# Cross attention of two token tiles: both score products first, two softmaxes interleaved

**Profiler page.** How to read it: one execution, slowest core, us unless ns; L and a number is a source line. 1 busy time by engine, 2 the same in 40 slices (tenths; PEclk the granted TensorE clock), 3 DMA queues, 4 the chain that set the end, 5 groups by cost and what they waited for, 6 DMA issues and landing times.

```text
span 3433.3 us, 43348 instructions
## 1 busy us (share of the span) xinstructions
PE 3316.6 (97%) x18535; PEld 2869.7 (84%) x18535; DVE 2009.0 (59%) x1568; ACT 1350.4 (39%) x887; POOL 0.2 (0%) x4
## 2 busy tenths in 40 slices
PE   8999999999989999999999989899999999999997
PEld 8988788887868888888878878789987888888886
DVE  6455556757666666664565675674445544445545
ACT  4333555433325444443333342343333444444332
POOL 0000000000000000000000000000000000000000
PEclk9999999999999999999999999999999999999999
DMA  7644455678425555565654445564545455555553
GB/s 264 207 145 154 168 184 209 220 247 296 167 92 196 189 183 188 185 208 190 215 176 157 165 144 179 177 208 161 170 160 184 158 183 185 195 195 185 196 194 124
DMA packets 309360, 635.58 MB, mean 185 GB/s; under 512 B 10825, under 2 KB 16757, under 8 KB 307061
## 3 DMA queue, kind: packets, MB, share of 16 engines
q1 hardware_dynamic: 296016, 587.50, 50.7%
q10 hardware_dynamic: 13220, 46.25, 3.7%
HBM read 618.51 MB, written 15.20 MB: 185 GB/s over the span
## 4 chain that ended last, share of the span: by engine, by line
PE 88%; DVE 7%; ACT 2%; issue 1%; DMA 1%; SPq 0%; ACTq 0%; DVEq 0%
PE ps L924 42%; PE ps L909 19%; PE ps L919 13%; PE ps L911 10%; PE ps L975 4%; DVE wlo L1332 1%; PE ps L979 1%; ACT whi L556 1%; DVE l_a L1385 1%; DVE tok L1504 1%; DVE tok L1509 1%; DMA wraw<-in_w_in 0%; DVE l_b L1385 0%; DVE m_t L1385 0%; DVE bst L1478 0%
## 5 line engine op out<-in xcount | busy, mean ns | idle before, releaser
L1332 DVE TENSOR_TENSOR wlo<-wraw,whi 128x2048 fp32r<-128x2048 f32 x549 | 1244.5, 2279 | 831.7 <-ACT whi L556 822.8
L556 ACT ACTIVATE whi<-wraw 128x2048 fp32r<-128x2048 f32 x549 | 1039.8, 1905 | 1462.1 <-PE ps L924 676.5
L909 PE MATMUL ps<-act_hl,whi 128*128 128x512 f32 x2816 | 979.4, 393 | 0.0
L911 PE MATMUL ps<-act_hl,wlo 128*128 128x256 f32 x2816 | 785.3, 279 | 0.0
L924 PE MATMUL ps<-whi,act_hl 128*128 128x512 f32 x2176 | 678.3, 393 | 7.8 <-DVE wlo L1332 7.8
L909 PEld LDWEIGHTS ps<-act_hl,whi 128*128 128x128 f32 x2816 | 528.4, 188 | 119.6 <-DVE act_hl L1385 0.3
L911 PEld LDWEIGHTS ps<-act_hl,wlo 128*128 128x128 f32 x2816 | 531.5, 189 | 0.0
L924 PEld LDWEIGHTS ps<-whi,act_hl 128*128 128x128 f32 x2176 | 408.1, 189 | 94.3 <-issue 5.5
L919 PE MATMUL ps<-act_hl,whi 128*128 128x256 f32 (+1 forms) x2400 | 441.9, 287 | 17.3 <-DVE wlo L1332 14.1
L924 PE MATMUL ps<-wlo,act_hl 128*128 128x512 f32 x1088 | 425.0, 391 | 0.0
L919 PEld LDWEIGHTS ps<-act_hl,whi 128*128 128x128 f32 (+1 forms) x2400 | 377.9, 193 | 21.1 <-issue 14.5
(11 more groups left out here) (295 smaller groups left out, 2415.8 us busy)
## 6 DMA issues: line engine op xcount, KB each, us to landing
wraw<-in_w_in SPq DMA_DIRECT2D x156, 1024.0 KB, 5.4
wraw<-in_w SPq DMA_DIRECT2D x132, 1024.0 KB, 5.2
wraw<-in_ffn_in SPq DMA_DIRECT2D x88, 1024.0 KB, 5.0
wraw<-in_ffn_out SPq DMA_DIRECT2D x44, 1024.0 KB, 5.1
wraw<-in_w_branch SPq DMA_DIRECT2D x16, 1024.0 KB, 5.1
wraw<-in_w_mix_out SPq DMA_DIRECT2D x16, 1024.0 KB, 5.6
wraw<-in_w_out SPq DMA_DIRECT2D x16, 1024.0 KB, 6.5
wraw<-in_xk SPq DMA_DIRECT2D x16, 1024.0 KB, 5.2
```

What stands on the lines that cost most here:

```text
L556: act.activation(whi[:, slot, k, c], wraw[:, slot, k, c], ACT.Copy).then_inc(hi_done, 1)
L909: pe.matmul(o, whi[:, slot, k, c:c + P], hi[:, kc, :, :], start=first, stop=False, skip_group_check=True)
L911: ins = pe.matmul(o[:, 0:T], wlo[:, slot, k, c:c + P], hi[:, kc, 0, :], start=False, stop=stop, skip_group_check=True)
L1332: dve.tensor_tensor(wlo[:, slot, k, c], wraw[:, slot, k, c], whi[:, slot, k, c].bitcast(F32), ALU.subtract).then_inc(lo_done, 1)
```

**Old kernel.**

| what | value |
|---|---|
| time before, median of 3 | 3431.28 us (3427.66 to 3432.61) |
| the profiled execution: its time, its span | 3435.08 us, 3433.3 us |
| TensorE matmul busy (PE) | 3316.6 us, 97% of the span |
| TensorE weight load busy (PEld) | 2869.7 us, 84% |
| VectorE busy (DVE) | 2009.0 us, 59% |
| ScalarE busy (ACT) | 1350.4 us, 39% |
| chain that ended last | PE 88%, DVE 7%, ACT 2% |
| mean granted TensorE clock | 0.988 |

**Computes.**

```python
def first_block(x, mem, ...):
    mem_n = layer_norm(mem, mem_ln_g, mem_ln_b)
    ...
        x = layer_norm(DEEPNORM_ALPHA * x + mixed, ln_mix_g[l], ln_mix_b[l])

        xa = cross_attention(x, mem_n, xattn_q[l], xattn_k[l], xattn_v[l], xattn_o[l])
        x = layer_norm(DEEPNORM_ALPHA * x + xa, ln_x_g[l], ln_x_b[l])

        ff = conv_ffn(x, ffn_in[l], ffn_conv_w[l], ffn_conv_b[l], ffn_out[l])
```

**Change tried.** The score products of both tiles are issued first, into two PSUM areas, and each tile has its own `x_s`. The fillers behind the scores (8 for the first tile, 7 for the second) become 5 behind both. ScalarE does both Exps before it copies any turned probabilities. VectorE takes the second tile's maximum ahead of the first tile's sum, and the second tile's subtraction behind the first tile's multiplication; the rounding of the last weight unit (`lo_to(ahead[0])`) moves behind the second tile's multiplication. The two tiles' answers have PSUM areas of their own, and each is split when it arrives.

```diff
@@ -269,7 +269,7 @@
         x_q = place("x_q", Y1, [P, 4, T])
         x_k = place("x_k", Y1 + 4 * KB, [P, 4, T])
         x_v = place("x_v", Y1 + 8 * KB, [P, NT, MIX])
-        x_s = place("x_s", Y1 + 12 * KB, [P, 4, T])
+        x_s = [place(f"x_s{t}", at, [P, 4, T]) for t, at in enumerate((Y1 + 12 * KB, Y1 + 20 * KB))]
         x_pt = place("x_pt", Y1 + 16 * KB, [P, NT, 4 * P])
 
         x2_s = place("x2_s", Y1 + 12 * KB, [P, 2, T])
@@ -776,7 +776,8 @@
             gains_for("x2")
             hi(4)
             for qt in range(NT):
-                mapping((x_s[:, :, :], x_s[:, :, :], ACT.Exp))
+                mapping((x_s[qt][:, :, :], x_s[qt][:, :, :], ACT.Exp))
+            for qt in range(NT):
                 for kt in range(NT):
                     save_turned(x_pt[:, kt, :], ps[:, PT_:PT_ + 512])
             hi(4)
@@ -1181,17 +1182,21 @@
             column(first_of="x1", turning=("x1", EARLY))
             saved()
             pe.wait_ge(kv_in, 32)
+            scores = (PC, 0)
+            answers = (PO, PC)
             for qt in range(NT):
                 for j in range(4):
-                    x = mm(ps[:, PC + j * T:PC + j * T + T], x_q[:, j, qt * P:qt * P + P], x_k[:, j, :], True, True)
+                    o = scores[qt] + j * T
+                    x = mm(ps[:, o:o + T], x_q[:, j, qt * P:qt * P + P], x_k[:, j, :], True, True)
                 x.then_inc(result_ready, 1)
-                stay_warm(0, 8 - qt)
+            stay_warm(1024, 5)
+            for qt in range(NT):
                 pe.wait_ge(left_ready, w.at("left"))
-                turn_probs(x_s, 4, T)
+                turn_probs(x_s[qt], 4, T)
                 for j in range(4):
                     for kt in range(NT):
-                        x = mm(ps[:, PO + j * P:PO + j * P + P], x_v[:, kt, j * P:j * P + P],
-                               x_pt[:, kt, j * P:j * P + P], j + kt == 0, kt == 1)
+                        o = answers[qt] + j * P
+                        x = mm(ps[:, o:o + P], x_v[:, kt, j * P:j * P + P], x_pt[:, kt, j * P:j * P + P], j + kt == 0, kt == 1)
                 x.then_inc(result_ready, 1)
             pe.wait_ge(operand, after("xa"))
             for cb in range(NB):
@@ -1827,12 +1832,34 @@
             lo_to(151)
             kept(copy(x_q[:, :, :], four(arrived(4))))
             ahead[0] = 152
+            top = [st[:, 4 * t:4 * t + 4] for t in range(NT)]
+            total = [st[:, 16 + 4 * t:20 + 4 * t] for t in range(NT)]
+            scores = [four(ps[:, at:at + 1024]) for at in (PC, 0)]
+
+            def below_top(t):
+                tt(x_s[t][:, :, :], scores[t], wide(top[t], T), ALU.subtract).then_inc(shifted, 1)
+
+            def shares(t):
+                dve.wait_ge(mapped, w.at("mapped"))
+                link(dve.tensor_reduce(total[t], x_s[t][:, :, :], AX, ALU.add))
+                link(dve.reciprocal(total[t], total[t]))
+                to_pe(tt(x_s[t][:, :, :], x_s[t][:, :, :], wide(total[t], T), ALU.mult))
+
+            from_pe()
+            link(dve.tensor_reduce(top[0], scores[0], AX, ALU.max))
+            below_top(0)
+            from_pe()
+            link(dve.tensor_reduce(top[1], scores[1], AX, ALU.max))
+            shares(0)
+            below_top(1)
+            lo_to(ahead[0] - 1)
+            shares(1)
+            lo_to(ahead[0])
             for qt in range(NT):
                 from_pe()
-                softmax(x_s[:, :, :], 4, T, src=four(ps[:, PC:PC + 1024]))
-                from_pe()
+                o = (PO, PC)[qt]
                 at = (slice(None), slice(0, 4), slice(qt * P, qt * P + P))
-                split(alt_h[at], alt_l[at], four(ps[:, PO:PO + 512]), "xa" if qt else None)
+                split(alt_h[at], alt_l[at], four(ps[:, o:o + 512]), "xa" if qt else None)
             residuals(tok, (1, 1, 1, 1), 155)
             dve.sem_inc(conv_done, 1)
             w.at("conv")
```

**Forecast.** No engine is full there; a dependent chain through VectorE, ScalarE and TensorE bounds it, then TensorE. Reordering gives 7.0 us, part of two clock gains of some 1.8 each brings 8.3 in all: 3423.0 us, range 3417.5 to 3427.5.

**After the run.** New time over old: 0.9978, so close to no change.

| | before | after |
|---|---|---|
| time, median of 13 runs | 3430.99 us (3427.66 to 3435.53) | 3424.02 us (3418.58 to 3427.27) |
| ratio, with its 95% interval | | 0.9978 (0.9970 to 0.9987) |
| span of the profiled execution | 3433.3 us | 3422.2 us |
| first maximum to first projection matmul | 30.00 us | 23.08 us |
| the four projection blocks | 23.77 us | 23.83 us |

The account below looks back on a forecast made before the run.

Parts of the forecast that it names:

- the step that failed: Second answers or projection's head may run at full clock, each worth some 1.8 us; part counted on, 8.3 us in all.
- The prediction let the second tile start when the first answers were done: Old chain before the output projection: second tile's part starts only at 969.68 us, when the first tile's answers are done.
- The sum of the order of steps: First maximum to first projection matmul: old durations in new order, half clock throughout, start the projection near 977.3 us, 7.0 earlier.
- A gain ahead of TensorE's work reaches the end: Behind the chain TensorE bounds the work, so a gain in the chain should reach the kernel's end nearly whole.
- the 0.2% that the forecast named: Whole kernel's time: faster by over 0.2% given 0.72, within 0.2% 0.23, slower 0.05.
- The first tile's copies waited behind the second Exp: ScalarE works in order, so copies of the first tile's turned halves follow the second Exp, delayed by nearly 2 us.
- The way to a slower end: Fewer fillers leave three of four projection blocks at half clock: 14 us lost, 3437 us; slower given 0.05.

**Why the prediction was right, and the step that failed.**

**The main cause.** The output projection of the first cross attention waits for a chain of small steps that passes between VectorE, ScalarE and TensorE, once for each of two token tiles. Run one after the other, these took 30.00 us from the first maximum to the first projection matmul; with the second tile's softmax put into the waits of the first they take 23.08 us, and the kernel's median fell by about as much, from 3430.99 to 3424.02 us. With fillers (matmuls whose results nobody reads) holding the granted clock at 1.00 in both orders, the stretch was 25.32 us one after the other and 18.74 us alternating, so the alternation itself is worth 6.6 us. A weight rounding of VectorE that had delayed the first tile's sum and left the chain is worth 1.0 us (9.04 for 10.03 us from the first maximum to the first answers with the alternation undone).

Two smaller terms make up the rest. The prediction let the second tile start when the first answers were done; in the old trace its maximum waited for its own scores, which TensorE did behind those answers, and these left the chain too. From the first answers to the second maximum 5.39 us passed before the change and 3.61 with the steps one after the other at full clock, where the split of the first answers stands in place of the scores. About 1.2 of these 1.8 us were half clock, so the scores leave some 0.5 us. Against the gains stands the clock. Half clock cost the new stretch 4.3 us (23.08 for 18.74 with fillers) and the old one about 3.2 (second answers 3.79 for 2.07 us, their transposes 1.53 for 1.32, first answers and second scores 5.30 for about 4.1). So 6.6, 1.0 and 0.5 less 1.2 give the 6.9. The 0.5 and the 3.2 are estimates from these rows, as the order before was not run at full clock.

**The sum of the order of steps was right, in part by luck.** Durations of the old trace, laid out in the new order with the answers at half clock, gave a stretch 7.0 us shorter; 6.92 was measured. Most points on the way agree: the end of the second Exp was forecast 8.8 us behind the first maximum and came at 8.7, the second answers were to start at 17.7 us and started at 17.72, the projection at 23.0 and came at 23.08. The point between them does not: the first answers were to start at 11.0 us and started at 10.59, as the end of the Exp and the copy, turn and copy behind it came 0.45 us sooner. The transposes (turns) and copies of the second tile then took 3.34 us, at half clock, and not 2.9. The two misses cancel.

**A gain ahead of TensorE's work reaches the end.** The prediction assumed this, and the medians agree with it: 6.97 us for 6.92 in the stretch. The interval of the ratio allows 4.5 to 10.3 us, so that they meet within 0.1 us is luck, and whether the gain is over the 0.2% that the forecast named stays open (0.22%, interval 0.13 to 0.30%). Single executions can't show it: two of the changed kernel had the same 23.08 us there and spans of 3422.2 and 3433.5 us. Most of that difference arose in the second block's feed-forward, where TensorE, at a granted clock of 1.00, ran 2540 matmuls in 440 us in one and 2493 in the other.

**The first tile's copies waited behind the second Exp, as forecast.** The forecast delay was nearly 2 us. With ScalarE's order put back tile by tile the first answers started 1.5 us earlier, and the stretch was 21.28 us, 1.8 shorter. That was not a free gain: the projection then took 24.96 us instead of 23.83, so 0.7 us were left by its end.

**The step that failed is the clock.** The prediction added 1.3 us, for a part of the second answers and of the projection's head that might run at full clock with the shorter gaps. Nothing of this came. The old trace had shown the first answers partly at half clock (granted 0.68 from 963 to 966 us), full clock again behind the second tile's scores and fillers (1.00 from 969 to 975 us), and half once more at the end (0.50 from 978 to 987 us). The 25 and 42 matmuls that the prediction set beside the two levels mix products of different forms, and the first stretch has waits in it, so of those rows only the granted clock shows the levels. The new order has no such fillers between the two answers: TensorE was busy for 0.81 us of the 3 us from 958 us on, the granted clock fell at 961 to 962 us, and it was 0.50 from 962 to 978 us. The answers took 3.78 and 3.79 us, the projection 23.83, like before. The sizes in that step were right and only their coming was wrong: with fillers in TensorE's waits, fifteen as in the kernel before, the clock stayed at 1.00, each answer product took 2.05 us (1.7 less), the projection 22.11 us (1.7 less), and 6.1 us went up to the projection's end. The Trainium skill ("TensorE: Matmul & The Clock Gate", Part 1) states that the array runs at 1.2 or 2.4 GHz, that the lower rate is the default and that activity releases the higher one. The traces agree in the two levels, granted 0.50 and 1.00, and in the direction: the same products went from 3.78 to 2.05 us when the waits were filled.

**The way to a slower end did not come.** Half clock through three projection blocks was named as the danger. The head of the projection did run at half clock, but no longer than before: 23.83 us for the four blocks against 23.77.

**What to carry to other kernels.**

When two independent tiles pass through the same chain of small steps on several engines, issue the second tile's steps in the waits of the first, and price it by laying the durations of the old rows out in the new order, engine by engine; here the total came within 0.1 us, with two steps off by 0.4 us in opposite directions. Price TensorE's clock in a sum of its own: here the chain became shorter and the clock still fell. Look where TensorE stands idle, and spread fillers over those waits (here worth 6.1 us in the trace, nearly as much as the reordering). For an effect of 0.2% read a stretch that comes again from execution to execution, and let medians of many runs only confirm it.

**What the runs showed of the hardware.**

The granted clock fell at the same place of the chain in both profiles of the same program: the stretch came to 23.08 and 23.08 us with the new order, 30.00 and 29.99 with the old. A change in the order of the small steps moves the fall: with ScalarE's order alone put back, or with the softmaxes one after the other, the first answers ran at full clock (2.05 and 2.07 us) with the same five fillers behind the scores, and the projection blocks took 24.96 and 22.07 us. Each of these two was profiled once.

A granted clock of 1.00 did not always mean the same pace. In one stretch of 440 us, busy throughout, TensorE ran 2540 or 2541 matmuls in six profiles and 2493 in two; the cause stays open.
